# Output projection of a decoder layer, walked chunk by chunk over the tokens, its weights streamed three times through one raw buffer

## The chip, the cores and the metric

The kernel runs on one core of one Trainium2 chip. The metric is the device time of one execution in microseconds (us); lower is better.

## The reference, cut to what matters

One layer of a hybrid decoder is computed for 1024 prompt tokens and 8 sample tokens, 1032 columns in all, model width 1024. The stage that the change touches computes the merge of three branches, its output projection, and the norm that the second feed-forward block (FFN) begins with:

```python
m = gates[:, :, 0] * (a_out @ w_oa) + gates[:, :, 1] * (b_out @ w_ob) + gates[:, :, 2] * (c_out @ w_oc)
x = x + m @ w_out
x = x + 0.5 * swiglu(rms_norm(x, g_ffn2), w2_gate, w2_up, w2_down)
```

`w_out` is 1024 x 1024 in float32.

## The kernel before, in words

Activations lie transposed in SBUF: 128 partitions by 8 tiles of features (`KD` = 8) by 1032 token columns. The columns are cut into three chunks of 352, 352 and 328 (`CHUNKS`, `NCH` = 3). Every float32 product is made of three matmuls on rounded parts (`product`, lines 426 to 428): weight high part by activation high part, weight low by activation high, weight high by activation low. One output tile of 128 features for one chunk is thus 8 x 3 = 24 matmuls; the text calls these 24 a product.

Weights come through `Stream` (lines 87 to 124). It has one raw buffer of 1 MB (two output tiles of 128 columns, t = 0 and 1) and two pairs of split buffers, high and low, one for each t. `load` (line 103) is issued by SP once both tiles of the pair before have been split. `split_high` (line 117, the activation is line 119) is done by ScalarE once the load has arrived: it rounds one tile. `split_low` (line 121, the subtraction is line 123) is done by VectorE behind it: it makes the remainder. TensorE waits for the remainder. So the raw buffer is free for the next load only when the remainder of its second tile is made.

The stage `blend` first runs 24 steps for the gates and branches. The last of them, step 23, leaves the mixed activations, which ScalarE and VectorE round into `uh` and `ul` (`mix_parts`). Then comes the output projection: 8 output tiles by 3 chunks, 24 products. Before the change they run pair by pair: for each pair of output tiles, for t = 0 and 1, for each of the three chunks. Each weight pair is loaded once, and used for six products. `Product` (line 1371) holds the loop; six PSUM banks take the products in turn. Product by product the other engines follow: VectorE adds the product to the residual `x` (line 2688; the tile is called outer in the trace), ScalarE squares the new `x` for the norm (`scalar_square`, line 381), GpSimd adds the square to a running sum (`add`, line 386). After every third product ScalarE and VectorE split the tile of the next pair.

When all eight tiles of a chunk are summed, TensorE takes the mean over the partitions with one matmul against a constant (`tensor_mean`, line 394), ScalarE takes the root (`scalar_root`, line 399), VectorE the reciprocal (`vector_invert`, line 404). In the pair-by-pair order the sums of all three chunks are complete only within the last three products. The root and reciprocal of chunk 0 are made in this stage; those of chunks 1 and 2 are handed to the next stage, `ffn`, by the object `Rest` (line 323, its argument `roots_from` = 1), and stand there among the first preparations of the second FFN. The stages are separated by a barrier over all engines.

At the end SP loads the first weights of the second FFN into the raw buffer (line 2511).

Of the kernel before, what the change touches and what calls it, by code (L numbers as in the profile page):

```python
# [11 lines left out]
ALU = mybir.AluOpType  # L12
# [3 lines left out]
P = 128  # L16
# [4 lines left out]
KD = D // P  # L21
CHUNKS = ((0, 352), (352, 352), (704, 328))
NCH = len(CHUNKS)
# [55 lines left out]
def chunk(c):  # L79
    return slice(CHUNKS[c][0], CHUNKS[c][0] + CHUNKS[c][1])  # L80


def width(c):
    return slice(0, CHUNKS[c][1])
# [2341 lines left out]
        pe.wait_ge(self.split, self.before[j] + (q + 1) * BRANCHES[j][1])  # L2426


def blend(nc, m, i, o, w_in, w_o, w_out, next_norm, then, attended):


# [5 lines left out]
    with Stage(nc, "blend") as st:  # L2437
# [25 lines left out]
        mix_low = [st.sem(f"mix_low{c}") for c in range(NCH)]  # L2463
        x_back = st.sem("x_back")
        steps = len(BRANCHES) * BRANCH_STEPS
        pairs = steps // 2
        out_pairs = KD // 2
        proj = Product(st, m, w_out, lambda i: i * (2 * P), out_pairs, then)
        proj.base += pairs
        norm = Norm(st, m, next_norm, (6, 7, 6), sq=gate[:, 0:2, :], ssum=spare)  # L2470
        block = st.block()
        stream, base = m.stream, m.stream.base
# [12 lines left out]
                jobs.append((samples, u - U_SAMPLE))  # L2485
            return jobs

        def tile_of_x(i, t, c):
            return m.x[:, bass.ds(i * 2 + t, 1), chunk(c)].rearrange("p a t -> p (a t)")

        @block.sync
        def _(sp):
            def load_o(p):
                j, n = divmod(p, BRANCH_STEPS // 2)
                if p:
                    sp.wait_ge(o_split, 2 * p)
                sp.dma_start(raw_o[:, 0:BRANCHES[j][1], :], w_o[BRANCHES[j][0]][:, :, n * 2 * P:(n + 1) * 2 * P]
                             ).then_inc(o_in, 16)

            load_o(0)  # L2500
            late.load(sp, 0, o_done)
            for p in range(1, pairs):
                j, n = divmod(p, BRANCH_STEPS // 2)
                if n == 1 and j:
                    late.load(sp, j, o_done)
                stream.load(sp, base + p, w_in, GATE_COL + BRANCHES[j][0] * D + n * 2 * P)
                load_o(p)
            for n in range(out_pairs):
                stream.load(sp, base + pairs + n, w_out, n * 2 * P)
            sp.wait_ge(stream.split, 2 * (base + pairs + out_pairs))  # L2510
            sp.dma_start(stream.raw[:, :, :], then).then_inc(m.raw_in, 16)

        @block.tensor
        def _(pe):
            def gate_units(s):
                t = s % 2
                pe.wait_ge(stream.split, base * 2 + s + 1)
                for c in range(NCH):

                    pe.wait_ge(mixed, NCH * s + c + 1)  # L2520
                    for k in range(KD):
                        last = product(pe, m.ps[:, c, width(c)], stream.high[t][:, k, :], stream.low[t][:, k, :],
                                       m.uh[:, k, chunk(c)], m.ul[:, k, chunk(c)], k == 0, k == KD - 1)
                    last.then_inc(gate_done, 1)
                    for job, u in sides(s, c):
                        job.tensor(pe, u)

            def out_units(s):
                t, j = s % 2, branch(s)
                kt = BRANCHES[j][1]  # L2530
                pe.wait_ge(o_split, s + 1)
                for c in range(NCH):
                    if s % BRANCH_STEPS == 0:
                        late.ready(pe, j, c)
                    pe.wait_ge(scaled_sem, NCH * s + c + 1)
                    for k in range(kt):
                        last = product(pe, m.ps[:, c, width(c)], o_h[t][:, k, :], o_l[t][:, k, :],
                                       late.high[:, k, chunk(c)], late.low[:, k, chunk(c)], k == 0, k == kt - 1)
                    last.then_inc(o_done, 1)
                    for job, u in sides(s, NCH + c):  # L2540
                        job.tensor(pe, u)

            for s in range(steps):
                gate_units(s)
                out_units(s)

            def mean(n):

                if n > NCH:
                    norm.tensor_mean(pe, n - NCH - 1, (out_pairs - 1) * units + n)  # L2550

            def bank_free(n):

                if n < NCH:
                    pe.wait_ge(mixed, NCH * steps + n + 1)

            pe.wait_ge(samples.att_taken, 4)
            proj.tensor_pair(pe, 0, ready=mix_low, before=bank_free)
            with pe.Fori(1, out_pairs - 1) as i:
                proj.tensor_pair(pe, i)  # L2560
            proj.tensor_pair(pe, out_pairs - 1, after=mean)
            norm.tensor_mean(pe, NCH - 1, out_pairs * units)

        @block.scalar
        def _(act):
            def high(s):
                t, j = s % 2, branch(s)
                kt = BRANCHES[j][1]
                act.wait_ge(o_in, (s // 2 + 1) * 16)
                if s >= 2:  # L2570
                    act.wait_ge(o_done, NCH * (s - 1))
                act.activation(o_h[t][:, 0:kt, :], raw_o[:, 0:kt, t * P:(t + 1) * P], ACT.Copy).then_inc(o_high, 1)

            def mix_parts(c, ks):
                for k in ks:
                    act.wait_ge(mixed, NCH * (steps - KD + k + 1) + c + 1)
                    act.activation(m.uh[:, k, chunk(c)], mix[:, k, chunk(c)], ACT.Copy).then_inc(mix_high, 1)

            def step(s):
                j, first, last = branch(s), s % BRANCH_STEPS == 0, s == steps - 1  # L2580
                for c in range(NCH):
                    if first and c < 2:
                        for q in ((0, 1), (2, 3, SLOTS))[c]:
                            late.scalar(act, j, q, o_done)
                    act.wait_ge(scaled_sem, NCH * s + c + 1)
                    act.activation(gate[:, c, width(c)], gate[:, c, width(c)], ACT.Sigmoid).then_inc(gated, 1)
                    for job, u in sides(s, c):
                        job.scalar(act, u)
                    if last and c < 2:
                        mix_parts(c, range(KD - 1))  # L2590
                if last:
                    mix_parts(0, (KD - 1,))
                    mix_parts(1, (KD - 1,))
                    mix_parts(2, range(KD - 1))
                stream.split_high(act, base + s // 2 + 1, s % 2)
                for c in range(NCH):
                    for job, u in sides(s, NCH + c):
                        job.scalar(act, u)
                if s + 2 < steps:
                    high(s + 2)  # L2600

            for t in range(2):
                high(t)
            attended.stores_over(act)
            for s in range(steps):
                step(s)
            mix_parts(2, (KD - 1,))

            def pair(i, last):
                for n in range(units):  # L2610
                    t, c = divmod(n, NCH)
                    act.wait_ge(proj.taken, (i + 1) * units + (n + 1))
                    norm.scalar_square(act, i * units + n, n % 2, tile_of_x(i, t, c), c)
                    if last and t == 1 and c == 1:
                        norm.scalar_root(act, 0)
                    if c == NCH - 1 and not last:
                        proj.scalar_next(act, i, t)
            with act.Fori(0, out_pairs - 1) as i:
                pair(i, False)
            pair(out_pairs - 1, True)  # L2620

        @block.vector
        def _(dve):
# [59 lines left out]
                step(s)  # L2683
            mix_parts(2, (KD - 1,), NCH * (KD - 1) + 2)

            def add(dve, i, t, c, src):
                x = tile_of_x(i, t, c)
                return dve.tensor_tensor(x, x, src, ALU.add)

            dve.wait_ge(x_back, 16)  # L2690

            with dve.Fori(0, out_pairs - 1) as i:
                proj.vector_pair(dve, i, add)
            proj.vector_pair(dve, out_pairs - 1, add, more=False)
            norm.vector_invert(dve, 0)

        @block.gpsimd
        def _(gp):
            pool.gpsimd(gp, attended)
            samples.gpsimd(gp)  # L2700
            gp.dma_start(m.x, m.x_kept).then_inc(x_back, 16)
            gp.wait_ge(o_split, steps)
            norm.pool_clear(gp)
            with gp.Fori(0, out_pairs) as i:
                for n in range(units):
                    norm.add(gp, i * units + n, n % 2, n % NCH)

        stream.base += pairs
        proj.close()
    return Rest(norm.parts, NCH, norm, 1)  # L2710


POOL_WINDOWS = (2, 4, 8, 16)
# [575 lines left out]
```

## Time and profile before

| | |
|---|---|
| time, median of 3 runs | 2474.02 us (2474.02 to 2474.31) |
| the profiled execution's own time | 2477.33 us |
| span of its trace | 2475.5 us |
| mean granted TensorE clock | 0.98 of 2.4 GHz |
| busy share of the span: TensorE, VectorE, ScalarE, GpSimd | 96%, 57%, 37%, 24% |
| output projection, last add ends | 1722.5 us |
| second FFN, first matmul | 1736.8 us |

All times of rows are from the start of the span. A matmul's duration in a row includes its pipeline, so the pace of TensorE is read from the distance between starts, not from the durations.

### The profile page before, as it was taken

The page shows a single profiled execution, that of the slowest core. Times are in us where ns is not written, and L with a number is a line of the kernel's source. Part 1 is how long each engine was busy: PE and PEld are TensorE (multiplying, and loading weights), DVE is VectorE, ACT ScalarE, POOL GpSimd, SP SyncE. Part 2 cuts the span into 40 slices and gives each one's busy share as a digit, 9 for nine tenths or more (in the row PEclk, how much of TensorE's full clock was granted, in tenths as well). Part 3 has the DMA queues.
Part 4 walks back from the last instruction along what each step waited for, and adds up shares of the span by engine and source line. Part 5 has one row for each costly group of instructions (what it writes and reads, how often), then busy time and mean ns, then how long its engine had stood idle before and what let it go on. Part 6 is the DMA issues. An engine that isn't in the chain of part 4 may idle for free. (4 is left out here: it accounts for less than half of the span.)

```text
span 2475.5 us, 41735 instructions
## 1 busy us (share of the span) xinstructions
PE 2380.7 (96%) x16883; PEld 2332.0 (94%) x16883; DVE 1406.2 (57%) x2348; ACT 904.7 (37%) x1890; POOL 602.2 (24%) x614
## 2 busy tenths in 40 slices
PE   5899999999999999999899999998599999999998
PEld 4899999999997899999899999998599999999998
DVE  7766666646564374544455644442966666654546
ACT  5433333334443142333422222132533333343544
POOL 2544353501020121011100200012435353531100
PEclk7999999999999999999999999999699999999999
DMA  3122323265552462112433531111022222255645
GB/s 107 52 80 76 93 73 93 69 202 185 180 198 88 164 202 64 36 60 72 126 113 102 174 126 60 60 35 34 29 91 69 86 69 86 78 161 174 203 157 177
DMA packets 168437, 266.69 MB, mean 108 GB/s; under 512 B 11157, under 2 KB 127381, under 8 KB 167864
## 3 DMA queue, kind: packets, MB, share of 16 engines
q1 hardware_dynamic: 151352, 200.36, 25.1%
q0 software_dynamic: 16896, 63.70, 7.8%
q8 instruction: 132, 2.16, 0.4%
q14 instruction: 57, 0.47, 0.1%
HBM read 219.18 MB, written 44.84 MB: 107 GB/s over the span
## 5 line engine op out<-in xcount | busy, mean ns | idle before, releaser
L426 PE MATMUL ps<-uh,stream_high 128*128 128x352 f32 (+1 forms) x1392 | 458.3, 329 | 8.6 <-DVEq L2678 7.0
L427 PE MATMUL ps<-uh,stream_low 128*128 128x352 f32 (+1 forms) x1392 | 447.4, 321 | 0.0
L428 PE MATMUL ps<-ul,stream_high 128*128 128x352 f32 (+1 forms) x1392 | 445.6, 320 | 0.0
L426 PEld LDWEIGHTS ps<-uh,stream_high 128*128 128x128 f32 x1392 | 263.5, 189 | 19.1 <-issue 16.7
L1252 DVE TENSOR_TENSOR ffn_part<-ffn_part,ps 128x258 f32<-128x258 f32 x352 | 147.1, 418 | 218.2 <-PE ps L1147 156.1
L427 PEld LDWEIGHTS ps<-uh,stream_low 128*128 128x128 f32 x1392 | 263.5, 189 | 1.6 <-issue 1.0
L428 PEld LDWEIGHTS ps<-ul,stream_high 128*128 128x128 f32 x1392 | 263.5, 189 | 0.0
L1174 ACT ACTIVATE ffn_part<-ps 128x258 f32<-128x258 f32 x264 | 102.1, 387 | 423.9 <-PE ps L1147 419.0
L1145 PE MATMUL ps<-ffn_rights,stream_high 128*128 128x258 f32 x704 | 202.4, 288 | 30.4 <-DVE ffn_rights L523 22.4
L1145 PE MATMUL ps<-uh,ffn_lefts_h 128*128 128x258 f32 x704 | 201.5, 286 | 12.4 <-DVE ul L523 6.2
L1146 PE MATMUL ps<-ffn_rights,stream_low 128*128 128x258 f32 x704 | 201.8, 287 | 0.0
L1147 PE MATMUL ps<-ffn_rights,stream_high 128*128 128x258 f32 x704 | 201.2, 286 | 0.0
L1147 PE MATMUL ps<-ul,ffn_lefts_h 128*128 128x258 f32 x704 | 200.5, 285 | 0.0
L1146 PE MATMUL ps<-uh,ffn_lefts_l 128*128 128x258 f32 x704 | 200.1, 284 | 0.0
L1145 PE MATMUL ps<-uh,stream_high 128*128 128x258 f32 x704 | 199.8, 284 | 0.0
L1146 PE MATMUL ps<-uh,stream_low 128*128 128x258 f32 x704 | 199.5, 283 | 0.0
L1147 PE MATMUL ps<-ul,stream_high 128*128 128x258 f32 x704 | 198.9, 283 | 0.0
L1327 POOL TENSOR_TENSOR ffn_hid<-ffn_hid,rstd 128x258 f32<-128x258 f32 x176 | 164.5, 955 | 74.7 <-ACT ffn_hid L1179 74.6
L426 PE MATMUL ps<-ffn_h_h,ffn_d_h 128*128 128x352 f32 (+1 forms) x528 | 168.5, 319 | 1.4 <-DVE ffn_d_l L714 1.4
L428 PE MATMUL ps<-ffn_h_l,ffn_d_h 128*128 128x352 f32 (+1 forms) x528 | 168.2, 319 | 0.0
L427 PE MATMUL ps<-ffn_h_h,ffn_d_l 128*128 128x352 f32 (+1 forms) x528 | 168.0, 318 | 0.0
L1145 PEld LDWEIGHTS ps<-ffn_rights,stream_high 128*128 128x128 f32 x704 | 135.5, 192 | 32.1 <-issue 32.1
(356 smaller groups left out, 6112.9 us busy)
## 6 DMA issues: line engine op xcount, KB each, us to landing
ffn_raw_d<-in_w_down SPq DMA_DIRECT2D x66, 512.0 KB, 3.3
stream_raw<-in_w_in SPq DMA_DIRECT2D x25, 1024.0 KB, 5.5
ffn_hid_out<-ffn_hid SPq DMA_DIRECT2D x88, 258.0 KB, 2.7
stream_raw<-in_w_gate SPq DMA_DIRECT2D x22, 1024.0 KB, 5.3
stream_raw<-in_w_up SPq DMA_DIRECT2D x22, 1024.0 KB, 6.0
stream_raw<-in_w_down SPq DMA_DIRECT2D x88, 256.0 KB, 3.2
ffn_raw_d<-in_w_down SPq DMA_DIRECT2D x44, 256.0 KB, 3.0
front_beside<-in_cache_mem_kv POOLq DMA_DIRECT2D x16, 512.0 KB, 5.0
```

The source lines that it names most:

```text
L426: pe.matmul(out, w_high, a_high, start=first, stop=False)
L427: pe.matmul(out, w_low, a_high, start=False, stop=False)
L428: return pe.matmul(out, w_high, a_low, start=False, stop=last)
L1145: pe.matmul(out, w_h[:, k, :], a_h[:, k, :], start=first, stop=False, skip_group_check=True)
L1146: pe.matmul(out, w_l[:, k, :], a_h[:, k, :], start=False, stop=False, skip_group_check=True)
L1147: end = pe.matmul(out, w_h[:, k, :], a_l[:, k, :], start=False, stop=last, skip_group_check=True)
L1174: act.activation(part[:, n, :], bank(g, 1), ACT.Copy).then_inc(copied, 1)
L1252: dve.tensor_tensor(part[:, slot, :], part[:, slot, :], bank(g, p), ALU.add).then_inc(taken, 1)
L1327: gp.tensor_tensor(tile, tile, m.rstd[:, columns(block % 2, j)], ALU.mult).then_inc(gated, 1)
```

## The change

The 24 products run chunk by chunk: all eight output tiles for chunk 0, then for chunk 1, then for chunk 2. With only two split tiles held, the weights have to be streamed once for each chunk: 12 loads of 1 MB in place of 4, 24 tile splits in place of 8. Each pair now serves two products. ScalarE and VectorE split a tile after every product. The root and the reciprocal of chunks 0 and 1 stand in the projection itself, after the fifth product (`MEAN_UNIT` = 4) of the chunk behind; `Rest` hands on chunk 2 alone. The loops over pairs are written out.

```diff
+MEAN_UNIT = 4
...
-        out_pairs = KD // 2
-        proj = Product(st, m, w_out, lambda i: i * (2 * P), out_pairs, then)
+        out_pairs = NCH * (KD // 2)
+        out_units = NCH * KD
+        proj = Product(st, m, w_out, None, out_pairs, then)
...
             for n in range(out_pairs):
-                stream.load(sp, base + pairs + n, w_out, n * 2 * P)
+                stream.load(sp, base + pairs + n, w_out, n % (KD // 2) * 2 * P)
             sp.wait_ge(stream.split, 2 * (base + pairs + out_pairs))
             sp.dma_start(stream.raw[:, :, :], then).then_inc(m.raw_in, 16)
...
-            pe.wait_ge(samples.att_taken, 4)
-            proj.tensor_pair(pe, 0, ready=mix_low, before=bank_free)
-            with pe.Fori(1, out_pairs - 1) as i:
-                proj.tensor_pair(pe, i)
-            proj.tensor_pair(pe, out_pairs - 1, after=mean)
-            norm.tensor_mean(pe, NCH - 1, out_pairs * units)
+            pe.wait_ge(samples.att_taken, 4)
+            for n in range(out_units):
+                c, t = n // KD, n % 2
                 if n < NCH:
                     pe.wait_ge(mixed, NCH * steps + n + 1)
+                pe.wait_ge(stream.split, 2 * proj.base + n + 1)
+                pe.wait_ge(proj.taken, n + 1)
+                for k in range(KD):
+                    if n % KD == 0:
+                        pe.wait_ge(mix_low[c], k + 1)
+                    last = product(pe, m.ps[:, n % proj.banks, width(c)], stream.high[t][:, k, :], stream.low[t][:, k, :],
+                                   m.uh[:, k, chunk(c)], m.ul[:, k, chunk(c)], k == 0, k == KD - 1)
+                last.then_inc(proj.done, 1)
+                if c and n % KD == MEAN_UNIT:
+                    norm.tensor_mean(pe, c - 1, c * KD)
+            norm.tensor_mean(pe, NCH - 1, out_units)
...
-            def pair(i, last):
-                for n in range(units):
-                    t, c = divmod(n, NCH)
-                    act.wait_ge(proj.taken, (i + 1) * units + (n + 1))
-                    norm.scalar_square(act, i * units + n, n % 2, tile_of_x(i, t, c), c)
-                    if last and t == 1 and c == 1:
-                        norm.scalar_root(act, 0)
-                    if c == NCH - 1 and not last:
-                        proj.scalar_next(act, i, t)
...
+            for n in range(out_units):
+                c = n // KD
+                act.wait_ge(proj.taken, proj.banks + n + 1)
+                norm.scalar_square(act, n, n % 2, tile_of_x(n), c)
+                if n + 2 < out_units:
+                    stream.split_high(act, proj.base + n // 2 + 1, n % 2)
+                if c and n % KD == MEAN_UNIT:
+                    norm.scalar_root(act, c - 1)
...
-            with dve.Fori(0, out_pairs - 1) as i:
-                proj.vector_pair(dve, i, add)
-            proj.vector_pair(dve, out_pairs - 1, add, more=False)
-            norm.vector_invert(dve, 0)
+            for n in range(out_units):
+                c = n // KD
+                x = tile_of_x(n)
+                dve.wait_ge(proj.done, n + 1)
+                dve.tensor_tensor(x, x, m.ps[:, n % proj.banks, width(c)], ALU.add).then_inc(proj.taken, 1)
+                if n + 2 < out_units:
+                    stream.split_low(dve, proj.base + n // 2 + 1, n % 2)
+                if c and n % KD == MEAN_UNIT:
+                    norm.vector_invert(dve, c - 1)
...
-    return Rest(norm.parts, NCH, norm, 1)
+    return Rest(norm.parts, NCH, norm, NCH - 1)
```

VectorE in the projection, before: one turn of the loop from the split of tile 0 (line 123) to the split of tile 1, with the adds to `x` (outer, line 2688) of three chunks between them.

```order
L123 TENSOR_TENSOR stream_low0<-stream_raw,stream_high0 128x1024
L1431 REGISTER_ALU
L2688 ISA
L2688 TENSOR_TENSOR outer<-outer,ps 128x352
L1431 REGISTER_ALU
L2688 ISA
L2688 TENSOR_TENSOR outer<-outer,ps 128x352
L1431 REGISTER_ALU
L2688 ISA
L2688 TENSOR_TENSOR outer<-outer,ps 128x328
L122 REGISTER_ALU
L123 TENSOR_TENSOR stream_low1<-stream_raw,stream_high1 128x1024
```

VectorE now, around the thirteenth product (n = 12), where the reciprocal of chunk 0 (line 404) stands; the adds are line 2691 here.

```order
L2691 TENSOR_TENSOR outer<-outer,ps 128x352
L123 TENSOR_TENSOR stream_low0<-stream_raw,stream_high0 128x1024
L404 RECIPROCAL rstd<-rstd 128x352
L2691 TENSOR_TENSOR outer<-outer,ps 128x352
L123 TENSOR_TENSOR stream_low1<-stream_raw,stream_high1 128x1024
```

Between the two splits of a pair stands one add instead of three, and twice in the stage a reciprocal as well.

ScalarE at the same place now; before, the table load and the root stood behind the last but one square of the stage (line 381, written to gate), with no split behind them.

```order
L119 ACTIVATE stream_high1<-stream_raw 128x1024
L381 ACTIVATE blend_gate<-outer 128x352
L119 ACTIVATE stream_high0<-stream_raw 128x1024
L399 ACT_TABLE_LOAD
L399 ACTIVATE rstd<-ps,eps 128x352
L381 ACTIVATE blend_gate<-outer 128x352
L119 ACTIVATE stream_high1<-stream_raw 128x1024
```

The table load and the root now stand between the two splits of one pair.

## Rows read from the trace of the kernel before

**Rows 1.** Stretches: us; busy PE, PEld, DVE, ACT, POOL; PEclk; DMA share; GB/s.

```profile
1660.00:1682.00 22.00, 22.00 (x142) 22.00 (x141) 5.53 (x8) 4.85 (x8) 5.12 (x6) 1.00 0.12 37
1723.00:1745.00 22.00, 5.57 (x26) 4.63 (x26) 17.88 (x12) 9.26 (x19) 11.49 (x6) 0.65 0.00 0
```

**Rows 2.** Timeline, TensorE, first matmul of the second product: start us, us, instruction.

```profile
1634.50 0.32 PE L426 MATMUL ps<-uh,stream_high 128*128 128x352 f32 x1
```

**Rows 3.** Timeline, VectorE, the projection.

```profile
1636.06 1.22 DVE L123 TENSOR_TENSOR stream_low<-stream_raw,stream_high 128x1024 fp32r<-128x1024 f32 x1
...
1646.14 0.52 DVE L2688 TENSOR_TENSOR outer<-outer,ps 128x352 f32 x1
1649.99 0.52 DVE L2688 TENSOR_TENSOR outer<-outer,ps 128x352 f32 x1 [3.33 <-PE ps L428]
1653.60 0.50 DVE L2688 TENSOR_TENSOR outer<-outer,ps 128x328 f32 x1 [3.08 <-PE ps L428]
...
1722.00 0.50 DVE L2688 TENSOR_TENSOR outer<-outer,ps 128x328 f32<-128x328 f32 x1 [3.67 <-PE ps L428]
```

**Rows 4.** The raw buffer's instructions, 1000 to 1800 us: count, ns min/median/max.

```profile
L119 ACT ACTIVATE stream_high<-stream_raw x43: 1042/1045/1062, 1012.0 to 1700.0; 128x1024 fp32r<-128x1024 f32 x43
L123 DVE TENSOR_TENSOR stream_low<-stream_raw,stream_high x43: 1215/1222/1227, 1013.1 to 1701.0; 128x1024 fp32r<-128x1024 f32 x43
...
DMA to landing us min/median/max: 5.0/5.3/13.7
```

**Rows 5.** DMA issues: count, KB each, median us to landing.

```profile
stream_raw<-in_w_out SPq DMA_DIRECT2D x4, 1024.0 KB, 5.1
...
stream_raw<-in_w_up SPq DMA_DIRECT2D x22, 1024.0 KB, 6.0
```

**Rows 6.** Timeline, SP and GpSimd, a load of the second FFN.

```profile
1831.36 0.37 SPq L627 DMA_DIRECT2D stream_raw<-in_w_gate  x1
...
1836.69 1.30 POOL L636 TENSOR_TENSOR ffn_sums<-stream_raw 128x512 f32<-128x512 f32 x1 [3.98 <-DMA stream_raw<-in_w_gate]
```

**Rows 7.** Timeline, ScalarE, the projection.

```profile
1643.34 0.48 ACT L381 ACTIVATE blend_gate<-outer 128x328 f32 x1 [3.44 <-DVE outer L2688]
1643.72 1.04 ACT L119 ACTIVATE stream_high<-stream_raw 128x1024 fp32r<-128x1024 f32 x1
1646.88 0.50 ACT L381 ACTIVATE blend_gate<-outer 128x352 f32 x1 [2.11 <-DVE outer L2688]
...
1718.88 1.28 ACT L399 ACT_TABLE_LOAD   x1
1720.17 0.55 ACT L399 ACTIVATE rstd<-ps,eps 128x352 f32<-128x352 f32 x1
```

**Rows 8.** Timeline, GpSimd, one addition of a square.

```profile
1647.53 0.95 POOL L386 TENSOR_TENSOR blend_raw_o<-blend_raw_o,blend_gate 128x352 f32<-128x352 f32 x1 [2.66 <-ACT blend_gate L381]
```

**Rows 9.** Timeline, VectorE, end of the projection and start of the second FFN.

```profile
1722.41 2.35 DVE L404 RECIPROCAL rstd<-rstd 128x352 f32<-128x352 f32 x1
...
1734.33 2.29 DVE L523 TENSOR_TENSOR ffn_rights<-ffn_rights_full,ffn_rights 128x1032 fp32r<-128x1032 f32 x1
...
1738.29 1.22 DVE L523 TENSOR_TENSOR ffn_rights<-ffn_rights_full,ffn_rights 128x1032 fp32r<-128x1032 f32 x1
...
1752.89 4.58 DVE L404 RECIPROCAL rstd<-rstd 128x352 f32<-128x352 f32 x2
```

**Rows 10.** Timeline, TensorE, last mean and a pause in the second FFN.

```profile
1724.09 0.82 PE L394 MATMUL ps<-blend_raw_o,mean 128*128 128x328 f32 x2 [1.54 <-POOL blend_raw_o L386]
...
1769.54 0.36 PE L1145 MATMUL ps<-ffn_rights,stream_high 128*128 128x258 f32 x1 [2.83 <-ACT ffn_part L1174]
```

**Rows 11.** Stretches, TensorE alone: us; busy us; PEclk; DMA share; GB/s.

```profile
1770.00:1772.00 2.00, 2.00 (x15) 0.69 0.00 0
1772.00:1774.00 2.00, 2.00 (x11) 0.50 0.00 0
1774.00:1776.00 2.00, 1.61 (x13) 0.95 0.00 0
```

More of the change, by code:

```diff
@@ L2486, in sides, with tile_of_x @@
             return jobs
-        def tile_of_x(i, t, c):
-            return m.x[:, bass.ds(i * 2 + t, 1), chunk(c)].rearrange("p a t -> p (a t)")
+        def tile_of_x(n):
+            return m.x[:, n % KD, chunk(n // KD)]
         @block.sync
@@ L2526, in gate_units, with branch_units @@
                         job.tensor(pe, u)
-            def out_units(s):
+            def branch_units(s):
                 t, j = s % 2, branch(s)
@@ L2544, in _ @@
                 gate_units(s)
[L2545 to L2552, printed above, removed]
+                branch_units(s)
+            pe.wait_ge(samples.att_taken, 4)
+            for n in range(out_units):
+                c, t = n // KD, n % 2
                 if n < NCH:
                     pe.wait_ge(mixed, NCH * steps + n + 1)
-            pe.wait_ge(samples.att_taken, 4)
-            proj.tensor_pair(pe, 0, ready=mix_low, before=bank_free)
-            with pe.Fori(1, out_pairs - 1) as i:
-                proj.tensor_pair(pe, i)
-            proj.tensor_pair(pe, out_pairs - 1, after=mean)
-            norm.tensor_mean(pe, NCH - 1, out_pairs * units)
+                pe.wait_ge(stream.split, 2 * proj.base + n + 1)
[9 more added lines that the diff above has]
+            norm.tensor_mean(pe, NCH - 1, out_units)
         @block.scalar
@@ L2607, in _ @@
             mix_parts(2, (KD - 1,))
-            def pair(i, last):
-                for n in range(units):
-                    t, c = divmod(n, NCH)
-                    act.wait_ge(proj.taken, (i + 1) * units + (n + 1))
-                    norm.scalar_square(act, i * units + n, n % 2, tile_of_x(i, t, c), c)
-                    if last and t == 1 and c == 1:
-                        norm.scalar_root(act, 0)
-                    if c == NCH - 1 and not last:
-                        proj.scalar_next(act, i, t)
-            with act.Fori(0, out_pairs - 1) as i:
-                pair(i, False)
-            pair(out_pairs - 1, True)
+            for n in range(out_units):
[6 more added lines that the diff above has]
+                    norm.scalar_root(act, c - 1)
         @block.vector
@@ L2684, in _ @@
             mix_parts(2, (KD - 1,), NCH * (KD - 1) + 2)
-            def add(dve, i, t, c, src):
-                x = tile_of_x(i, t, c)
-                return dve.tensor_tensor(x, x, src, ALU.add)
             dve.wait_ge(x_back, 16)
-            with dve.Fori(0, out_pairs - 1) as i:
-                proj.vector_pair(dve, i, add)
-            proj.vector_pair(dve, out_pairs - 1, add, more=False)
-            norm.vector_invert(dve, 0)
+            for n in range(out_units):
[7 more added lines that the diff above has]
+                    norm.vector_invert(dve, c - 1)
         @block.gpsimd
@@ L2703, in _ @@
             norm.pool_clear(gp)
-            with gp.Fori(0, out_pairs) as i:
-                for n in range(units):
-                    norm.add(gp, i * units + n, n % 2, n % NCH)
+            for n in range(out_units):
+                norm.add(gp, n, n % 2, n // KD)
         stream.base += pairs
         proj.close()
-    return Rest(norm.parts, NCH, norm, 1)
+    return Rest(norm.parts, NCH, norm, NCH - 1)
 POOL_WINDOWS = (2, 4, 8, 16)
```

## Prediction

> **What bounds the kernel now.** I read the busy time by stretch first. In the output projection TensorE is busy for the whole of every stretch, at a granted clock of 1.00, that is 2.4 GHz, while VectorE and ScalarE work a quarter of the time and the DMA engines an eighth [rows 1]. So the stage is bound by its products, and the work of the other engines is hidden, the loads too. The timelines give the pace: adds follow each other 3.85 us apart for a product of 352 columns and 3.61 for one of 328 [rows 3]. Behind the stage comes a gap: between 1723 and 1745 TensorE is busy 5.57 of 22 us, at a clock of 0.65, and VectorE 17.88 [rows 1]. There the preparations of the second FFN on VectorE are the bound. The change touches both places: it spends loads and splits where TensorE is the bound, and takes two instructions out of the place where VectorE is.
>
> **Part 1: the products.** Their number, shape and operands stay: 16 of 352 and 8 of 328 columns. The price by itself is 0. Of the two means that move ahead, each takes TensorE under 1 us [rows 10], in a stage that, as the next part shows, leaves it idle; 0.
>
> **Part 2: the loads and splits.** A pair of tiles now feeds two products, 2 x 3.85 = 7.7 us of TensorE, instead of six. In this time the raw buffer has to be loaded and split once. There is one raw buffer, so load and split follow each other, and the order written for ScalarE and VectorE puts an add and a square between the two splits. I follow one pair from the landing of its load:
>
> - Round tile 0 on ScalarE: 1.05 us; remainder on VectorE: 1.22, begun 0.04 later [rows 4]. Until here 2.3 us.
> - VectorE's next in order is the add of the product before: 0.52 [rows 3]. It is done at 2.8. TensorE is through with that product by then: its two products fill 7.7 us from 2.3 on, until 10.0 of the turn before.
> - ScalarE squares it 0.22 later (add 1646.14 + 0.52, square 1646.88) and takes its next instruction 0.4 after the square's start (1643.34 to 1643.72) [rows 3, 7]. That is 3.45.
> - Round tile 1 and remainder of tile 1: 1.05 + 0.04 + 1.22, at 5.75 us [rows 4].
> - SP is waiting for this remainder and issues the next load, which lands 5.1 us after the issue, the median of the four w_out loads [rows 5]. A waiting engine starts at about the landing: a load issued at 1831.36 had its reader running at 1836.69, 5.33 later, in a stage where loads take 5.3 [rows 4, 6]. With 0.1 for both handoffs the turn is 5.75 + 5.2 = 10.9 us.
>
> So a pair costs 10.9 us instead of 7.7. The projection is no longer bound by TensorE but by this chain through SP, the DMA, ScalarE and VectorE, and TensorE pauses some 3.2 us in each turn. All the cover that the loads had is gone.
>
> The first pair is split as before: the remainder of its second tile ends at 1636.06 + 1.22 = 1637.28 [rows 3]. That already costs something, since the second product now uses tile 1: before, it began at 1634.50 on tile 0 [rows 2], and now waits until 1637.3. From there eleven turns for pairs 1 to 11: 11 x 10.9 = 119.9.
>
> Twice there is a root and a reciprocal between the splits of a pair. In the pair after the thirteenth product ScalarE adds a table load of 1.28 and a root of 0.55 behind the rounding of tile 0 [rows 7], done at 1.05 + 1.8 = 2.85; VectorE's reciprocal takes 2.35 [rows 9], done at 5.2, where the add would have begun at 2.3: 2.9 us. After the twenty-first product no table is loaded, the root is done before VectorE is free, and the reciprocal adds 2.35. Together 5.2; the add, and behind it square and split, wait behind VectorE's reciprocal, and SP behind them.
>
> The last remainder is thus ready at 1637.3 + 119.9 + 5.2 = 1762.4. The last product, 3.6 us, ends at 1766.0; before, its add began at 1722.00 [rows 3]. **The stage ends 44.0 us later.** What follows the last product (add, square, sum, mean) is unchanged: the old reciprocal, 1722.41 + 2.35 = 1724.76, ended before the last mean, 1724.09 + 0.82 = 1724.91 [rows 9, 10], so that moving it away gains nothing there. The load for the FFN is issued at 1762.4 and lands at 1767.5, under that tail: 0.
>
> **Part 3: small terms.** GpSimd adds a square from 0.65 us after the square's start, for 0.95 [rows 7, 8]: from 3.7 to 4.65 of the turn. The remainder of tile 1 begins at 4.5. VectorE's subtraction of two SBUF operands took 2.29 us while GpSimd worked and 1.22 when it did not [rows 9], so an overlap costs. I take the 0.1 of overlap, eleven times, 1.1 us; the ends are 0 and 11 x 0.95 = 10.5.
>
> The clock: after a pause of 2.83 us that ended at 1769.54 TensorE worked on, yet the clock fell to 1.2 GHz (0.69, then 0.50) and was back within 1774 to 1776 [rows 10, 11]. Pauses of 3.2 us will do this too, in many turns. What such a fall gives away is 2 x (0.31 + 0.50 + 0.05) = 1.7 us of work. In the turn this is free: 7.7 + 1.7 = 9.4 is still under 10.9. At the last pair it is not: between 0 and 3.6 us; I take 1. The Trainium skill (TensorE: Matmul & The Clock Gate, section HAM oscillation — how this bites in real kernels) tells of a loop in which every burst behind a DMA wait began at the lower clock. The trace agrees as far as one pause goes; by that rule the sum here would stay, unless the slow level fills the turns, which is the second rival.
>
> **Part 4: the second FFN.** Of the two reciprocals that stood at 1752.89 for 4.58 us one is gone, 2.3 us off VectorE, which is the bound there [rows 9]. Between 0 (if GpSimd or the clock sets the pace) and 4; I take 2.3. What is late next is the work behind it on VectorE.
>
> **Sum:** 44.0 + 1.1 + 1.0 - 2.3 = +43.8 us. The profiled execution took 2477.33, so it would take 2521; the median shown is 3.3 lower, 2474.02, and the prediction is 2474.0 + 43.8 = **2518 us**. A difference under 0.2%, 5 us, can't be told from none.
>
> **The rivals.**
> - *The loads hide, no change (0.03).* The turn would have to be under 7.7 us, so the landing under 5.2 - 3.2 = 2 us. Then TensorE is the bound again: 15 products of 3.85 and 8 of 3.61 from 1637.3 end at 1724.0, 2 us later than now, and the FFN gives 2.3 back: 2474, not slower. For it speaks that the loads are hidden now and the DMA engines are seven eighths idle [rows 1]; against it, that no load of this buffer between 1000 and 1800 us landed in under 5.0 [rows 4].
> - *The clock makes TensorE the bound (0.09).* If the products ran at 1.2 GHz throughout, a pair would take 15.4 us, over the turn: twice 86.6 from 1637.3 ends at 1810.5, 88.5 us later: about 2560. In between lie turns with two such falls, 7.7 + 2 x 1.7 = 11.1, that pass the turn by 0.2 only: eleven of them, 2520. For it speaks the fall after a pause; against it, that the clock came back while TensorE worked on [rows 11], and that slower products shorten the pauses.
> - *Slower loads (0.06).* The loads of w_up took 6.0 [rows 5], beside stores; the slowest 13.7 [rows 4], beside other queues. Nothing else is issued in this stage. At 6.0 the turn is 11.8: 2528.
> - *Overlapping handoffs (0.02).* If each of five handoffs in the turn is 0.1 us shorter, it is 10.4: 2512.
>
> **The numbers.** My forecast, 0.80, spans 2511 to 2525 by the bounds of its terms (landings 5.0 to 5.2, FFN 0 to 4, clock 0 to 3.6, overlap 0 to 3). The range 2508 to 2531 adds the slower loads and the shorter handoffs, and leaves out the hidden loads and the clock in full, about 0.1. Slower: 0.96, all but the hidden loads; same 0.03; faster 0.01, if these also gain more in the FFN than 2.3.
>
> **What would show it.** Right: 12 issues of w_out about 10.9 us apart, with two turns longer by 2 to 3; some 12 waits of TensorE on a remainder, for the first tile of a pair, near 3.2 us each; ScalarE's rounding of every first tile waiting on the DMA; granted clock in the stage under 1.00 without the turns being longer; one reciprocal less in the FFN's start. Wrong: turns near 7.7 (the loads were hidden), turns over 11.5 with TensorE busy throughout (the clock), or landings far from 5.1.

## The result, and the profile after

The changed kernel took 2514.52 us (median of four runs, 2513.32 to 2516.19), against 2474.02 for the kernel before: +40.5 us, a ratio of 1.0161 with a 95% interval of 1.0149 to 1.0173. The forecast was 2518, slower.

First the stretches again: us; busy PE, PEld, DVE, ACT, POOL; PEclk; DMA share; GB/s. The first is in the projection, the second behind it.

```profile
1660.00:1682.00 22.00, 17.82 (x101) 17.23 (x100) 6.81 (x8) 6.00 (x8) 3.76 (x4) 0.92 0.33 105
1762.00:1784.00 22.00, 5.71 (x26) 4.77 (x26) 16.05 (x11) 8.95 (x17) 11.48 (x6) 0.67 0.02 5
```

Beside [rows 1] TensorE is no longer full in the projection, the granted clock is 0.92 instead of 1.00, and VectorE, ScalarE and the DMA engines are still far from full. No engine is full all the time: the sign of a chain of waits. One turn of that chain, in the timelines of VectorE and then of ScalarE (start us, us, instruction, the idle time before it and what ended it):

```profile
1684.28 1.23 DVE L123 TENSOR_TENSOR stream_low<-stream_raw,stream_high 128x1024 fp32r<-128x1024 f32 x1 [4.69 <-ACT stream_high L119]
1685.42 0.51 DVE L2691 TENSOR_TENSOR outer<-outer,ps 128x352 f32<-128x352 f32 x1
1687.45 1.23 DVE L123 TENSOR_TENSOR stream_low<-stream_raw,stream_high 128x1024 fp32r<-128x1024 f32 x1 [1.51 <-ACT stream_high L119]
```

```profile
1683.19 1.06 ACT L119 ACTIVATE stream_high<-stream_raw 128x1024 fp32r<-128x1024 f32 x1 [3.07 <-DMA stream_raw<-in_w_out]
1685.97 0.50 ACT L381 ACTIVATE blend_gate<-outer 128x352 f32<-128x352 f32 x1 [1.72 <-DVE outer L2691]
1686.38 1.04 ACT L119 ACTIVATE stream_high<-stream_raw 128x1024 fp32r<-128x1024 f32 x1
```

Read in order of time: rounding of tile 0 at 1683.19, which the landing released; remainder 1684.28; add 1685.42; square 1685.97; rounding of tile 1 at 1686.38; its remainder 1687.45, done at 1688.68. Then SP issues the next load, and ScalarE waits for it. The remainders of tile 1 start at 1634.08 for the first pair, then at 1644.70, 1655.33, 1666.00, 1676.80, 1687.45, 1698.04, then 1711.58, and so on: from one to the next, nine plain turns have a mean of 10.68 us (10.56 to 10.85), the two with a reciprocal 13.54 and 12.85.

The waits of TensorE between 1630 and 1762 (us in total, times, longest), and the issues of the DMA (count, KB each, median us to landing):

```profile
PE ps L426 <- DVE stream_low L123: 22.4, 11, 3.4
PE ps L426 <- issue: 4.5, 2, 2.7
```

```profile
stream_raw<-in_w_out SPq DMA_DIRECT2D x12, 1024.0 KB, 5.1
```

TensorE waits thirteen times: the view puts eleven waits down to a remainder, and the two of "issue", at the second and third product (2.71 and 1.80 us, until 1635.40 and 1642.86), end 0.1 us behind a remainder as well. The loads land as fast as before [rows 5], only three times as many. The start of the second FFN:

```profile
1792.24 2.19 DVE L404 RECIPROCAL rstd<-rstd 128x328 f32<-128x328 f32 x1
```

One reciprocal where [rows 9] had two for 4.58 us.

### The profile page after: what moved, and what is told of

Its sections match the earlier page's. It is cut to its first block and busy times, and to the rows that moved or that the text cites. A ratio compares the mean times of both kernels' runs of the same rounds, so it can differ in the third digit from the quotient of the medians.

```text
span 2511.6 us, 41661 instructions
## 1 busy us (share of the span) xinstructions
PE 2391.8 (95%) x16883; PEld 2339.3 (93%) x16883; DVE 1417.4 (56%) x2364; ACT 920.7 (37%) x1906; POOL 603.3 (24%) x614
## 5 line engine op out<-in xcount | busy, mean ns | idle before, releaser
L426 PE MATMUL ps<-uh,stream_high 128*128 128x352 f32 (+1 forms) x1392 | 463.8, 333 | 35.6 <-DVE stream_low L123 22.4
```

Source lines behind the costliest of these rows:

```text
L426: pe.matmul(out, w_high, a_high, start=first, stop=False)
```

## The experiments

Every kernel below is the changed kernel with one edit, unless another base is named. Each was run beside the kernel before, so the differences to that are compared; for the changed kernel it is +40.5.

**1. Two halves, each loaded as soon as its tile is free.** Same bytes, same operations, same buffer; this parts the buffer's turn from the bytes.

```diff
-    stream.load(sp, base + pairs + n, w_out, n % (KD // 2) * 2 * P)
+    if n == 0:
+        stream.load(sp, base + pairs, w_out, 0)
+        continue
+    for t in range(2):
+        sp.wait_ge(stream.split, 2 * (base + pairs + n) - 1 + t)
+        sp.dma_start(stream.raw[:, :, t * P:(t + 1) * P],
+                     w_out[:, :, bass.ds(n % (KD // 2) * 2 * P + t * P, P)]
+                     ).then_inc(second_half if t else stream.arrived, 16)
...
+    if n % 2:
+        act.wait_ge(second_half, 16 * (n // 2 + 1))
     stream.split_high(act, proj.base + n // 2 + 1, n % 2)
```

> Edit: each pair's transfer is issued as two of 512 KB, one for each tile, the first as soon as the remainder of the first tile has been made. Same bytes, same operations, same buffer. Chain theory (it is the buffer's turn that costs, not the bytes): the turn falls to TensorE's 7.7 us, eleven turns 32 us less, the two reciprocals hold it up by 1 to 2.5 each: 2514.5 -> 2480 to 2485. Rival, the bytes of the three-fold loads cost the time: turn stays near 10.7, 2512 to 2516. Rival, the clock that falls in the pauses makes the products long: it would be back at 1.00 here, so this run alone does not separate it from the chain; the run with extra matmuls does.

Measured: 2479.74, +5.4, ratio 1.0022 (1.0013 to 1.0032). Three-fold bytes cost 35 us less as soon as the buffer's halves turn by themselves. VectorE's timeline has a remainder every 3.86 us, TensorE's pace:

```profile
1642.97 1.23 DVE L123 TENSOR_TENSOR stream_low<-stream_raw,stream_high 128x1024 fp32r<-128x1024 f32 x1 [1.51 <-ACT stream_high L119]
1644.79 0.52 DVE L2701 TENSOR_TENSOR outer<-outer,ps 128x352 f32<-128x352 f32 x1 [0.59 <-PE ps L428]
1646.83 1.23 DVE L123 TENSOR_TENSOR stream_low<-stream_raw,stream_high 128x1024 fp32r<-128x1024 f32 x1 [1.51 <-ACT stream_high L119]
```

and the waits of TensorE for weights are down to the one at the start ("issue") and two pauses at the reciprocals:

```profile
PE ps L426 <- issue: 2.7, 1, 2.7
PE ps L426 <- DVE stream_low L123: 2.5, 2, 1.3
```

So the three-fold bytes as such are not the cause. The pauses add up to 5.2 us and the second FFN gives 2.4 back (see below); the rest of the 5.4 is not accounted for.

**2. Both halves, but issued together, where the one load was.** The edit to run 1 is the wait alone, `2 * (base + pairs + n)` for both. It parts the earlier start from the smaller transfer.

> Edit: the two 512-KB transfers of the run with halves, but both issued only after the pair's second remainder, as the one transfer was. Chain theory: what the halves won was the earlier start, not the smaller transfers; the first half lands 0 to 1.1 us sooner than the whole did (4.0 us was the half's own landing, 5.1 the whole's), so the turn is 9.6 to 10.7 and the time 2502 to 2515. Rival, smaller transfers in themselves made the gain: near the 2479.7 of the run with halves.

Measured: 2503.55, +28.5, ratio 1.0117 (1.0102 to 1.0133). The six turns ahead of the first reciprocal are 9.55 to 9.87 us. In SP's and ScalarE's timelines:

```profile
1663.44 0.99 SPq L2519 DMA_DIRECT2D stream_raw<-in_w_out  x2
```

```profile
1667.74 1.06 ACT L119 ACTIVATE stream_high<-stream_raw 128x1024 fp32r<-128x1024 f32 x1 [2.24 <-DMA stream_raw<-in_w_out]
```

The first rounding begins 4.30 us after the issue; in the changed kernel it is 5.14 (1678.05 to 1683.19). So of the 35 us that the halves win, 12 come from a first half that lands sooner, with the second hidden behind the first tile's split, and 23 from issuing it before the second tile is through. The range of my expectation allowed the 12, but its sentence that the earlier start was what won, and not the smaller transfers, was too strong.

**3. Half the bytes in one load.** From the second pair on, the second half of the contraction rows is left out.

```diff
-    stream.load(sp, base + pairs + n, w_out, n % (KD // 2) * 2 * P)
+    if n == 0:
+        stream.load(sp, base + pairs, w_out, 0)
+        continue
+    sp.wait_ge(stream.split, 2 * (base + pairs + n))
+    sp.dma_start(stream.raw[:, 0:KD // 2, :], w_out[:, 0:KD // 2, bass.ds(n % (KD // 2) * 2 * P, 2 * P)]
+                 ).then_inc(stream.arrived, 16)
```

> Edit: from the second pair on, each load brings only the first half of the contraction rows (512 KB); the other half of the buffer keeps the first pair's weights, so the projection is computed with wrong weights there. All roundings, remainders, products and waits are as in the changed kernel. Chain theory: the landing goes into the turn one for one; at the 3.3 us that the 512-KB loads of the down weights took, instead of 5.1, the turn falls by 1.8 to about 8.9, eleven turns 20 us less, 2514.5 -> about 2495. Rival, TensorE or VectorE sets the turn and the landing lies beside it: 10.7, 2514.

Measured: 2494.94, +19.9, ratio 1.0078 (1.0063 to 1.0094): 20.6 us less than the changed kernel, by eleven shorter landings.

```profile
stream_raw<-in_w_out SPq DMA_DIRECT2D x11, 512.0 KB, 3.4
```

The landing fell by 1.7, and the six turns ahead of the first reciprocal are 8.9 to 9.1 with a mean of 9.0, 1.7 less too: the landing is in the turn one for one.

**4. More work for TensorE in the pauses.**

```diff
+    if n % 2 and 1 < n < 20:
+        for k in range(12):
+            pe.matmul(m.ps[:, 7, width(0)], m.uh[:, k % KD, 0:P], m.uh[:, k % KD, chunk(0)],
+                      start=True, stop=True)
```

> Edit: after nine of the second tiles (n = 3, 5 ... 19) TensorE does 12 more matmuls of 352 columns into the PSUM bank 7, which nothing reads until later; about 12 x 0.16 = 1.9 us each, 17 us in all. Chain theory (TensorE pauses about 3 us in a turn): they fit in the pauses, turns stay 10.7, 2514.5 within 2 us; the granted clock in these turns rises, and nothing is won by it. Rival, TensorE's own work at the lower clock sets the turn: about 17 us more (2531), or less time if the higher clock shortens the products by more than that.

Measured: 2514.19, +39.8, ratio 1.0163 (1.0146 to 1.018): no change. The groups of lines on TensorE, 1640 to 1760, have the added matmuls, 18.8 us of them:

```profile
L2566 PE MATMUL ps<-uh 128*128 128x352 f32 x108 | 18.8, 323 | 0.0
```

Two of the twelve 10-us stretches of the changed kernel (us, busy us, PEclk, DMA share, GB/s) and, below them, the projection from its second product to just behind its last add; then the same of this run:

```profile
1640.00:1650.00 10.00, 8.20 (x42) 0.83 0.29 95
...
1660.00:1670.00 10.00, 7.29 (x37) 0.83 0.26 75
...
1635.40:1763.00 127.60, 102.11 (x556) 0.91 0.30 99
```

```profile
1640.00:1650.00 10.00, 7.97 (x50) 1.00 0.25 77
...
1660.00:1670.00 10.00, 9.33 (x58) 1.00 0.27 82
...
1636.16:1764.70 128.54, 112.96 (x664) 0.96 0.30 99
```

With the pauses filled the granted clock is 1.00 in ten of the twelve stretches, where it was in five. Without the 18.8 us and 108 matmuls added TensorE was busy 112.96 - 18.84 = 94.1 us in place of 102.1, for the same 556 matmuls: the products took 8 us less at the higher level, and the kernel not one. That is the second rival, shown wrong: the lower level only filled time in which TensorE would have waited. The Trainium skill (TensorE: Matmul & The Clock Gate, section HAM oscillation — how this bites in real kernels) describes bursts behind a DMA wait that each begin at the lower level. The trace of the changed kernel agrees in part: of its thirteen bursts behind a wait two begin so, at 1664.12 and 1752.50, five begin at 2.4 GHz and fall to 1.2 within 1.4 us, and six keep 2.4. Two stretches in which a burst begins behind a wait, at 1653.44 and at 1664.12:

```profile
1653.00:1655.00 2.00, 1.56 (x10) 1.00 0.00 0
1664.00:1666.00 2.00, 1.88 (x6) 0.50 0.00 0
```

**5. Both splits side by side.** For the second tile of each pair (`n % 2`), rounding and remainder stand ahead of square and add. VectorE's part is below; ScalarE's is alike, with a wait of its own for the product that still reads the tile (`act.wait_ge(proj.done, n + 1)`).

```diff
+    if n % 2 and n + 2 < out_units:
+        stream.split_low(dve, proj.base + n // 2 + 1, n % 2)
     dve.tensor_tensor(x, x, m.ps[:, n % proj.banks, width(c)], ALU.add).then_inc(proj.taken, 1)
-    if n + 2 < out_units:
+    if not (n % 2) and n + 2 < out_units:
         stream.split_low(dve, proj.base + n // 2 + 1, n % 2)
```

> Edit: in the second tile of each pair ScalarE rounds the coming weight tile and VectorE makes its remainder ahead of that tile's add and square, so that both roundings and remainders follow the landing directly. Bytes, matmuls and the one raw buffer are as in the changed kernel. Chain theory (the turn is load + landing 5.2, first rounding 1.05, two remainders 1.22 each): plain turn 10.68 -> about 8.75 us, eleven turns 21 us less, 2514.5 -> about 2493. Rival, TensorE with its lower granted clock sets the turn: turn stays 10.7, 2514. Rival, the rate at which HBM gives the three-fold bytes sets the turn: stays 10.7, 2514.

Measured: 2499.62, +25.3, ratio 1.0105 (1.0088 to 1.0122): 15 us less than the changed kernel, not 21. So the add and the square did lie on the chain, but something else is late next. ScalarE's timeline, two turns:

```profile
1659.82 2.00 ACT L119 ACTIVATE stream_high<-stream_raw 128x1024 fp32r<-128x1024 f32 x2 [2.18 <-DMA stream_raw<-in_w_out]
...
1668.53 1.06 ACT L119 ACTIVATE stream_high<-stream_raw 128x1024 fp32r<-128x1024 f32 x1 [1.12 <-DMA stream_raw<-in_w_out]
1670.21 1.06 ACT L119 ACTIVATE stream_high<-stream_raw 128x1024 fp32r<-128x1024 f32 x1 [0.62 <-PE ps L428]
```

In the first turn both roundings follow the landing; in the second the rounding of tile 1 waits 0.62 us for TensorE, which still reads the old tile 1. The first turn is 8.70 long (remainder of tile 0 at 1660.92, then 1669.62), the next 9.22 (1678.84); five turns from 1642.56 to 1688.56 have a mean of 9.20. I had costed the chain through the DMA and left out that a tile is overwritten only when its product is through: near 8.7 the two chains are about level. TensorE's lateness lengthens two of the five turns; the last of them, 9.72, has both roundings behind the landing, and there the load took 6.1 us (issued at 1681.34, read at 1687.47). The granted clock is 1.00 in all of the five. Further on TensorE is late at the lower level too: from 1712.04 on it works at 0.50, and the rounding of tile 1 at 1720.88 waits 1.53 us for it.

```profile
1712.00:1715.00 3.00, 2.96 (x11) 0.50 0.20 49
```

```profile
1720.88 1.06 ACT L119 ACTIVATE stream_high<-stream_raw 128x1024 fp32r<-128x1024 f32 x1 [1.53 <-PE ps L428]
```

So with the shorter turn the lower level is no longer free; what it costs here no run parts.

**6. Mean, root and reciprocal one tile later**, `MEAN_UNIT = 5` for 4: the reciprocal then stands behind the second remainder, under the load.

> Edit: mean, root and reciprocal of a done chunk come after the sixth tile of the next chunk and not after the fifth, so VectorE does the reciprocal after the second remainder of a turn, while the next load is under way, and not between the two remainders. Chain theory: the two long turns (13.54 and 12.85) become plain ones of 10.7, 5.0 us less, 2514.5 -> 2509.5. Rival, the long turns come from something else that stands there (the root's table load, the add on GpSimd beside the reciprocal): they stay longer by 1 us or more each, 2511 to 2515.

Measured: 2509.95, +35.6, ratio 1.0144 (1.0127 to 1.0161): 4.9 us less than the changed kernel. No turn is long at a reciprocal any more. The longest, 11.68, has the first one in it, but there the load was late: issued at 1710.86, ahead of the reciprocal (1711.47), and read only 6.16 us later.

```profile
1717.02 1.06 ACT L119 ACTIVATE stream_high<-stream_raw 128x1024 fp32r<-128x1024 f32 x1 [2.29 <-DMA stream_raw<-in_w_out]
```

So root and reciprocal, which this edit moves together, cost what they hold up, not their own time.

**7. and 8. Together.** Run 7 joins the halves, the splits ahead of add and square for both tiles, and the later mean; run 8 also splits the first pair's second tile ahead of the last chunk's mix tiles, on both engines.

> Edit: halves as before, rounding and remainder ahead of square and add for both tiles, and mean, root and reciprocal after the sixth tile. Theory: TensorE's pauses at the two reciprocals (1.2 and 1.3 us seen, and the add behind each) go, 2479.7 -> about 2477; what is left over the kernel before is the second product's wait at the start (2.7). Rival, the 5 us over the kernel before lie elsewhere: unchanged, 2479 to 2480.

> Edit: the previous run's, and at the start of the projection both engines do the rounding and the remainder of the first pair's second tile ahead of the last chunk's seven mix tiles. Theory: the second product no longer waits, 2.7 us less than the previous run, and the FFN start keeps its 2.3 us of one reciprocal: about 2474, 2472 to 2475, level with the kernel before (2474.4). Rival, the wait at the start only moves to the third chunk's parts or to the first product: 2476 to 2478.

Measured: 2477.50, +2.4, ratio 1.0012 (1.0003 to 1.0021), and 2473.56, -1.5, ratio 0.9995 (0.9986 to 1.0004). TensorE's waits in run 7, then in run 8:

```profile
PE ps L426 <- issue: 2.7, 1, 2.7
PE ps L394 <- POOL blend_raw_o L386: 2.0, 1, 2.0
PE ps L426 <- DVE stream_low L123: 0.5, 1, 0.5
```

```profile
PE ps L394 <- POOL blend_raw_o L386: 2.0, 1, 2.0
PE ps L426 <- DVE stream_low L123: 0.5, 1, 0.5
PE ps L426 <- issue: 0.3, 1, 0.3
```

The pauses at the reciprocals are down to 0.5, then the wait at the start to 0.3. Run 8 does the work in the new order with all three passes over the weights, 42 us below the changed kernel (40.5 + 1.5) and level with the kernel before. It beats the changed kernel; that it beats the other can't be said.

## Why the prediction was right

- **The bound changes from TensorE to the chain through the raw buffer.** Right, and shown: halves take 35 of the 40 us back at the same bytes (run 1), the landing counts one for one (run 3), work added to TensorE costs nothing (run 4).
- **The turn, 10.9 us.** Measured 10.68. The step that was too dear is the one from remainder to square. Forecast: 1.22 + 0.52 + 0.22 = 1.96 from the start of the remainder of tile 0 to that of the square. Measured: 1684.28 to 1685.97 = 1.69. The add starts 1.14 after the remainder does, 0.09 before its recorded end, and the square 0.04 behind the add; the 0.22 of handoff, read off one pair of rows [rows 3, 7], did not recur. The other steps held: rounding to remainder 1.09, load 5.14 from issue to reader. This is the direction of the fourth rival, at half its size. Eleven times 0.22 is 2.4 us of the 3.3 between +43.8 and +40.5. Why the 0.22 did not recur could be seen in the kernel before: adds in its loop have a square 0.19 to 0.23 behind their end, the last six, which stand outside the loop, 0.03 to 0.04; in the changed kernel all stand outside a loop. The square behind the last add before, 1722.00 + 0.50 [rows 3]:

```profile
1722.53 0.48 ACT L381 ACTIVATE blend_gate<-outer 128x328 f32<-128x328 f32 x1 [1.80 <-DVE outer L2688]
```

- **The pauses of TensorE, 3.2 each.** The eleven waits for the first tile of a pair are 1.1 to 3.4 us, 2.2 on the mean. Six are 2.0 to 3.4; the other five, behind products in which the clock fell to 1.2 GHz, are 1.1 to 1.9: slower products filled part of the pause.
- **The reciprocals, 5.2.** The long turns are 2.86 and 2.17 over the plain mean, 5.0. Moving root and reciprocal took 4.9 away (run 6).
- **The wait at the start.** The second product waits 2.7 us; run 8 took 2.4 of it away and stood 3.9 us under run 7 (2477.50 to 2473.56), with intervals of 0.1%, over 2 us, on either side of each ratio.
- **GpSimd's overlap, 1.1.** Not there: VectorE's second remainder starts at 1687.45, GpSimd's add of 0.95 from 1686.55 ends at 1687.50, and the remainder keeps its 1.23. With 0.05 us of overlap no run here tests the price. The price was also misread: the 1.22 at 1738.29 [rows 9] is no row without GpSimd, which worked beside most of it, so these rows show one overlap that goes with a longer subtraction and one that does not:

```profile
1738.44 3.32 POOL L527 TENSOR_TENSOR ul_full<-ffn_rights_full,ul_full 128x1032 f32<-128x1032 f32 x1 [2.91 <-DVE ffn_rights_full L527]
```

- **The clock, 1.0.** In the turns free, as forecast and shown by run 4. At the last product the add follows the end of the remainder (1756.56 + 1.23) by 3.97 us, against 3.6 forecast. That 0.4 is not the clock, which is 1.00 there; 3.6 is the distance of products that follow each other, and this one starts behind a wait. The last fall, from 1752.50, lies in the product ahead, which was through when the remainder was. So the clock cost nothing.

```profile
1757.80:1761.80 4.00, 3.92 (x25) 1.00 0.69 216
```

Nor does the pause that the prediction names agree as far as it says: from 1769.54 on TensorE began at 2.4 GHz, and the fall came over 1 us later.

```profile
1769.00:1770.00 1.00, 0.46 (x4) 1.00 0.00 0
1770.00:1771.00 1.00, 1.00 (x10) 0.89 0.00 0
```

- **The second FFN, -2.3.** From the first rounding of the FFN (1767.51, before 1728.15, +39.36) to the multiplication behind the reciprocals (1794.47, before 1757.51, +36.96) the distance shrank by 2.4.
- **The sum.** The first w_out load is issued at 1602.28, against 1604.26 before, so the two traces are 1.98 apart before the stage. The last add, 1761.76 against 1722.00 [rows 3], is then 41.7 later in the stage, against 44.0 + 1.1 + 1.0 = 46.1 forecast; less 2.4, that is 39.3 in one pair of profiles, with 40.5 in the medians. The 4.4 between are the turns (2.4), the overlap (1.1), the clock (0.6 with the last product) and the reciprocals (0.2): all terms that were off were too dear, and none made up for another. The range does not come out of its bounds as stated: they add up to 2513 to 2526, not 2511 to 2525. The time lies in both.

## What to carry to other kernels

A single buffer is hidden while its whole turn (load, each split, each thing that stands between the splits in an engine's order, the next issue) is shorter than the work it feeds; with the work per load cut to a third it was the bound here, and no engine and not the DMA was full. What helped most was not fewer bytes (half of them: 20.6 us) but returning the buffer in pieces (35 us). And before paying for a faster TensorE or a steadier clock, put extra matmuls in the pauses: if the time stays, TensorE is not what is waited for. That holds for the kernel it was tried on: in run 5, with a turn 1.5 us shorter, TensorE was already late at times.

## What was not expected of the hardware

The landing is far from proportional to bytes: 1024 KB took 5.1 us, 512 KB 3.4 (run 3). 512 KB in twice as many rows of half the width, 512 B each instead of 1 KB, took 4.0 in run 1:

```profile
stream_raw<-in_w_out SPq DMA_DIRECT2D x22, 512.0 KB, 4.0
```

That is 0.6 us more. Whether it is the width of the rows is not shown: in run 1 a half is issued every 3.86 us, so some landings also overlap the next transfer. Run 1 hid it. Nor is every landing at the median: single ones of 1024 KB took 6.1 to 6.8 us in runs 4, 5 and 6, and lengthened turns in runs 5 and 6 as shown there. For scale, the Trainium skill (DMA: Bandwidth & Descriptors, section Anatomy of one DMA — SWDGE (gpsimd) path) fits 2.0 us plus the bytes at 436 GB/s for transfers issued by GpSimd, which makes an estimate of 4.4 and 3.2 us; these, issued by SP, took 5.1 and 3.4, so the measured step for 512 KB is 1.7 us, not 1.2.
